# Two-layer hybrid trunk: router matmuls in four column groups, ranks tile by tile, one normalisation on GpSimd, low parts behind the packing

## What was changed

- `router(t)`: the padded router weights (32 columns, 20 used) are now stationary; the tokens of a tile move past them. Four k tiles go to four column groups of the array, in two halves, and give four partial sums of 32 rows each, `ps[g*32:(g+1)*32, t, 0:128]`.
- `copy_groups` on ScalarE and `add_groups` on TensorE add the four partial sums and transpose them back with a 0/1 matrix `sum_groups`.
- The padded weights lie where the rotary tables `sin` and `cos` were; GpSimd clears them, and VectorE writes the folded weights in the retention's last step (`fold_columns`) instead of at the fold.
- Both halves of tile 1's transpose are separated; the first one goes ahead of tile 0's router.
- `rank_rows` and `choose` run for one tile at a time; the softmax's maximum and difference come behind the scan, its sums behind the first windows.
- Tile 1 is normalised on GpSimd, ahead of its `places`, not on VectorE.
- Both `gather_low` come behind the packing; the gather multiplies both high parts first, then both low parts.
- ScalarE reads the first place just ahead of its first window.

```diff
             def mixture(L, used):
-                for t in range(TT):
-                    if t == 1:
-                        transpose_z(L, 1)
-                    for k in range(KT):
-                        if k % 4 == 0:
-                            pe.wait_ge(zT_ready, 4 * L + 2 * t + k // 4 + 1)
-                        last = mm(ps[:, t, 0:NR], zT[:, k, t * P:(t + 1) * P],
-                                  w_router[:, L, k, :], start=(k == 0), stop=(k == KT - 1))
-                    last.then_inc(logits_ps, 1)
+                def router(t):
+                    for half in range(2):
+                        pe.wait_ge(zT_ready, 4 * L + 2 * t + half + 1)
+                        for g in range(4):
+                            k = 4 * half + g
+                            last = mm(ps[g * COLS:(g + 1) * COLS, t, 0:P], w_columns[L][:, k, :],
+                                      zT[:, k, t * P:(t + 1) * P], start=(half == 0), stop=(half == 1))
+                    last.then_inc(group_ps, 1)
+                def add_groups(t):
+                    pe.wait_ge(groups_copied, of_layers + TT * L + t + 1)
+                    mm(ps[:, t, S:S + NR], group_sums[:, t, :], sum_groups[:, :], start=True, stop=True)\
+                        .then_inc(logits_ps, 1)
+                pe.wait_ge(fold_done, 3)
+                transpose_z_half(L, 1, 0)
+                router(0)
+                transpose_z_half(L, 1, 1)
+                add_groups(0)
+                router(1)
+                add_groups(1)
                 pe.wait_ge(tri_ready, 1)
                 keep_busy(3, 12)
...
             def gather(L):
                     product(k, 0, 0)
-                pe.wait_ge(x_low, TT * L + 1)
+                pe.wait_ge(packed_ready, TT * L + 2)
+                pe.wait_ge(x_high, TT * L + 2)
+                for k in range(KT):
+                    product(k, 0, 1)
+                pe.wait_ge(x_low, TT * L + 2)
                 for k in range(KT):
                     product(k, 1, 0)
-                pe.wait_ge(packed_ready, TT * L + 2)
-                pe.wait_ge(x_high, TT * L + 2)
-                pe.wait_ge(x_low, TT * L + 2)
-                for k in range(KT):
-                    product(k, 0, 1)
                     product(k, 1, 1).then_inc(gather_ps, 1)
...
+            def copy_groups(L, t):
+                act.wait_ge(group_ps, of_layers + TT * L + t + 1)
+                af(group_sums[:, t, :], ps[:, t, 0:P], ACT.Copy).then_inc(groups_copied, 1)
...
-                for t in range(TT):
-                    copy_zT(L, t)
...
+                copy_zT_half(L, 0, 0)
+                copy_zT_half(L, 0, 1)
+                gather_high(L, 0)
+                copy_zT_half(L, 1, 0)
+                copy_groups(L, 0)
+                copy_zT_half(L, 1, 1)
+                copy_groups(L, 1)
+                gather_high(L, 1)
...
+            def fold_columns():
+                dve.wait_ge(fold_done, 1)
+                dve.wait_ge(pool_const, 5)
+                for L in range(2):
+                    stt(w_columns[L][:, :, 0:NR], fold_sum[:, 1, L:L + 1, :].to_broadcast([P, KT, NR]), -1.0 / D,
+                        w_router[:, L, :, :], ALU.mult, ALU.add).then_inc(fold_done, 1)
...
+                def choose(t):
+                    dve.wait_ge(ln_rstd, 4 * L + t + 1)
+                    dve.wait_ge(logits_ps, TT * L + t + 1)
+                    then(stt(logits[:, t, :], ps[:, t, S:S + NR], rstd[:, t:t + 1], b_router[:, L, :],
+                             ALU.mult, ALU.add))
+                    rank_rows(t)
+                    then(ts(of_group[:, t, :], r_rank[:, t, 0:G], 0.0, None, ALU.is_equal))
+                    return stt(chosen[:, t, :].rearrange("p (g e) -> p g e", g=G),
+                               r_rank[:, t, G:NR].rearrange("p (g e) -> p g e", g=G), 1.5,
+                               of_group[:, t, :].unsqueeze(2).to_broadcast([P, G, E]), ALU.is_lt, ALU.mult)
+                then(choose(0))
+                choose(1).then_inc(chosen_ready, 1)
...
                 pack(0)
                 pack(1)
+                gather_low(L, 0)
                 gather_low(L, 1)
...
+            def normalise(L, t):                     # GpSimd, tile 1
+                pool.wait_ge(z_ready, 4 * L + 4)
+                pool.wait_ge(ln_rstd, 4 * L + t + 1)
+                pool.wait_ge(xn_ready, TT * L + 1)
+                nc.gpsimd.tensor_scalar(x_tok[:, t, :], z[:, t, :], mean_var[:, t, 0:1], rstd[:, t:t + 1],
+                                        ALU.subtract, ALU.mult).then_inc(xn_ready, 1)
```

More of the change, by code:

```diff
@@ L57 @@
 NE = G * E
+COLS = 32
 SLOTS = 64
@@ L175, in build @@
         logits = sb("logits", [P, TT, NR])
+        sum_groups = sb("sum_groups", [P, NR])
+        w_columns = tuple(of[:, 0:S].rearrange("p (k n) -> p k n", k=KT) for of in (sin, cos))
+        assert KT * COLS == S and P // COLS == 4
         ln_cols = sb("ln_cols", [P, 8, KT])
@@ L243, in build @@
             xsT, o = carve(work, o, 2, KT, P)
+            group_sums = carve(work, o, TT, P)[0]
             silu_a, o = carve(work, o, FF)
@@ L373, in build @@
         oT_ready = sem("oT_ready")
+        group_ps, groups_copied, of_layers = yT_ps, yT_high, 2 * HR
         M = [{n: sem(f"{n}{L}") for n in (
@@ L744, in output_tail, with transpose_z_half @@
                     last.then_inc(mix_done, 1)
+            def transpose_z_half(L, t, half):
+                pe.wait_ge(z_ready, 4 * L + 2 * t + half + 1)
+                for j in range(4):
+                    k = 4 * half + j
+                    last = nc.tensor.transpose(ps[:, 4 + 2 * t + half, j * P:(j + 1) * P],
+                                               z[:, t, k * P:(k + 1) * P], ident)
+                last.then_inc(xT_ps, 1)
             def transpose_z(L, t):
                 for half in range(2):
[L749 to L754, removed]
+                    transpose_z_half(L, t, half)
             def transpose_x(t, half):
@@ L1220, in _, with copy_zT_half, gather_high @@
                     yT_high_part(HR - 1)
[L1222 to L1227, removed]
+            def copy_zT_half(L, t, half):
+                act.wait_ge(xT_ps, 4 * 2 * L + 2 * t + half + 1)
+                af(zT[:, 4 * half:4 * half + 4, t * P:(t + 1) * P],
+                   ps[:, 4 + 2 * t + half, :].rearrange("p (k n) -> p k n", n=P), ACT.Copy)\
+                    .then_inc(zT_ready, 1)
+            def copy_groups(L, t):
+                act.wait_ge(group_ps, of_layers + TT * L + t + 1)
+                af(group_sums[:, t, :], ps[:, t, 0:P], ACT.Copy).then_inc(groups_copied, 1)
+            def gather_high(L, t):
+                act.wait_ge(xn_ready, TT * L + t + 1)
+                act.wait_ge(mix_done, 4 * L + 4)
+                af(x_parts[:, 0, t, :], x_tok[:, t, :], ACT.Copy).then_inc(x_high, 1)
             def copy_xT(t):
@@ L1259, in mixture @@
                 m = M[L]
-                for t in range(TT):
-                    copy_zT(L, t)
-                    act.wait_ge(xn_ready, TT * L + t + 1)
-                    act.wait_ge(mix_done, 4 * L + 4)
-                    af(x_parts[:, 0, t, :], x_tok[:, t, :], ACT.Copy).then_inc(x_high, 1)
+                copy_zT_half(L, 0, 0)
[5 more added lines that the diff above has]
+                copy_groups(L, 1)
                 if L == 0:
@@ L1285, in first_of @@
                     return act.value_load(first_place[0:1, 2 * i + 1:2 * i + 2], min_val=0, max_val=PACKED)
-                act.wait_ge(rounds_ready, L + 1)
-                at = first_of(0)
                 for half in range(2):
@@ L1297, in mixture @@
                     act.wait_ge(places_ready, 3 * L + 3)
+                    if half == 0:
+                        act.wait_ge(rounds_ready, L + 1)
+                        at = first_of(0)
                     window(0, half, at)
@@ L1490, in constants @@
                    own_column[:, 0:PAIRS].unsqueeze(2).unsqueeze(2).to_broadcast([P, PAIRS, 2, NE]), ALU.is_equal)
+                nc.vector.tensor_reduce(sum_groups[:, :], ident.rearrange("p (g r) -> p r g", r=COLS)[:, 0:NR, :],
+                                        AX.X, ALU.add)
                 nc.vector.tensor_copy(spread[:, 0:P], ident).then_inc(ident_ready, 1)
@@ L1514, in fold_sums_in @@
                 then(last)
+                tt(b_router[:, :, :], b_router[:, :, :], fold_sum[:, 0, :, :], ALU.add).then_inc(fold_done, 1)
+            def fold_columns():
+                dve.wait_ge(fold_done, 1)
+                dve.wait_ge(pool_const, 5)
                 for L in range(2):
-                    stt(w_router[:, L, :, :], fold_sum[:, 1, L:L + 1, :].to_broadcast([P, KT, NR]), -1.0 / D,
-                        w_router[:, L, :, :], ALU.mult, ALU.add)
-                tt(b_router[:, :, :], b_router[:, :, :], fold_sum[:, 0, :, :], ALU.add).then_inc(fold_done, 1)
```

(54 more changed lines are left out.)

## The computation

```python
x = layer_norm(DEEPNORM_ALPHA * x + mix, ln_gain[i, 0], ln_bias[i, 0])
...
group_logits = t @ w_group + b_group                 # 4 groups
g_sel = argmax(group_logits)                         # top-1 group
exp_logits = (t @ w_router + b_router).reshape(-1, 4, 4)
top_val, top_idx = lax.top_k(exp_logits[g_sel], 2)   # top-2 experts in it
combine = one_hot(g_sel) * g_gate * expert_w         # softmax weights
for gi in range(4):
    h = einsum('td,edf->tef', t, w_in[gi])           # 1024 -> 512
    a, u = split(h, 2)
    out += einsum('tef,efd->td', silu(a) * u * combine[:, gi], w_out[gi])
```

## Baseline

| what | us |
|---|---|
| median of three runs | 547.39 (547.19 to 550.02) |
| profiled execution: its own time | 548.16 |
| profiled execution: its span | 546.2 |
| PE busy | 521.0 (95%) |
| VectorE (DVE) busy | 292.0 (53%) |
| ScalarE (ACT) busy | 203.4 (37%) |
| GpSimd (POOL) busy | 52.2 (10%) |
| PE share of the chain that ended last | 80% |
| HBM read | 152.00 MB, 280 GB/s over the span |

### One profiled run, no edit

The page is one execution under the profiler, slowest core; times in us unless marked ns, Lnnn a source line. Parts: engine busy times, 40 slices in busy tenths (PEclk is TensorE's granted clock), DMA queues, the critical chain, the costliest instruction groups (busy, mean ns, idle before and its releaser), DMA issues.

```text
span 546.2 us, 7377 instructions
## 1 busy us (share of the span) xinstructions
PE 521.0 (95%) x2697; PEld 337.7 (62%) x2697; DVE 292.0 (53%) x542; ACT 203.4 (37%) x353; POOL 52.2 (10%) x60
## 2 busy tenths in 40 slices
PE   8999999999999998999999998999997999999992
PEld 4899789789777887543334336776686543334330
DVE  2877767648638468722232218799768523232226
ACT  3563344353335345522111114457643332111112
POOL 0300000000000003061000005000003061000001
PEclk9999999999999998999999999999998999999997
DMA  8999644544443567499999999996360499999952
GB/s 286 403 416 419 241 127 156 212 154 155 154 155 90 220 215 295 152 422 421 422 420 422 421 421 308 241 325 260 89 220 1 169 423 421 419 422 421 422 230 77
DMA packets 23317, 153.53 MB, mean 281 GB/s; under 512 B 2977, under 2 KB 3265, under 8 KB 5361
## 3 DMA queue, kind: packets, MB, share of 16 engines
q1 hardware_dynamic: 21808, 145.62, 69.8%
q0 software_dynamic: 1040, 6.26, 3.1%
q10 hardware_dynamic: 432, 1.18, 0.7%
HBM read 152.00 MB, written 1.05 MB: 280 GB/s over the span
## 4 chain that ended last, share of the span: by engine, by line
PE 80%; DMA 8%; DVE 7%; issue 2%; ACT 2%; DVEq 0%; ACTq 0%
PE ps L848 18%; PE ps L652 14%; PE ps L589 8%; PE ps L870 8%; DMA ring_high<-in_w_moe_in 7%; PE ps L718 5%; PE ps L881 4%; PE ps L955 4%; PE ps L729 3%; PE ps L773 3%; PE ps L1039 2%; PE ps L801 1%; PE ps L626 1%; PE ps L621 1%; DVE z L1660 1%
## 5 line engine op out<-in xcount | busy, mean ns | idle before, releaser
L1427 DVE TENSOR_TENSOR ret_parts<-ring_low,ret_parts 128x1024 fp32r<-128x1024 f32 x61 | 74.5, 1224 | 62.8 <-ACT ret_parts L1144 62.7
L1144 ACT ACTIVATE ret_parts<-ring_low 128x1024 fp32r<-128x1024 f32 x61 | 64.5, 1059 | 93.5 <-PE ps L652 50.6
L848 PE MATMUL ps<-ring_low,moe_work 128*64 128x512 f32 x320 | 78.5, 594 | 1.0 <-DMA ring_low<-in_w_moe_in 1.0
L652 PE MATMUL ps<-ret_parts 128*128 128x512 f32 x336 | 78.8, 394 | 0.0
L652 PEld LDWEIGHTS ps<-ret_parts 128*128 128x128 f32 x336 | 62.9, 188 | 14.0 <-issue 1.0
L1847 DVE TENSOR_TENSOR moe_parts<-ps,moe_parts 128x512 fp32r<-128x512 f32 x32 | 22.1, 692 | 75.3 <-ACT moe_parts L1314 75.3
L1314 ACT ACTIVATE moe_parts<-ps 128x512 fp32r<-128x512 f32 x32 | 19.1, 597 | 108.3 <-PE ps L870 108.3
L870 PE MATMUL ps<-ring_low,moe_work 128*64 128x512 f32 x224 | 58.4, 598 | 0.0
L848 PEld LDWEIGHTS ps<-ring_low,moe_work 128*64 128x64 f32 x320 | 25.0, 137 | 45.4 <-issue 44.6
L848 PE MATMUL ps<-ring_high,moe_work 128*64 128x512 f32 x176 | 49.5, 593 | 0.9 <-DMA ring_high<-in_w_moe_in 0.9
L589 PE MATMUL ps<-ret_parts 128*128 128x256 f32 x384 | 46.7, 283 | 0.0
(11 more groups left out here) (247 smaller groups left out, 654.1 us busy)
## 6 DMA issues: line engine op xcount, KB each, us to landing
ring_low<-in_w_moe_in SPq DMA_DIRECT2D x40, 1024.0 KB, 13.4
ring_low<-in_w_moe_out SPq DMA_DIRECT2D x28, 1024.0 KB, 12.7
ring_low<-in_w_ret_in SPq DMA_DIRECT2D x22, 1024.0 KB, 12.0
ring_high<-in_w_moe_in SPq DMA_DIRECT2D x22, 1024.0 KB, 15.2
ring_low<-in_w_ret_out SPq DMA_DIRECT2D x8, 1024.0 KB, 4.9
ln_rows<-in_ln_rows POOLq DMA_DIRECT2D x4, 1024.0 KB, 13.0
ring_low<-in_w_swa_in SPq DMA_DIRECT2D x4, 1024.0 KB, 21.4
ring_high<-in_w_swa_out SPq DMA_DIRECT2D x6, 512.0 KB, 30.4
```

Source lines behind the costliest of these rows:

```text
L652: last = mm(ps[:, vg_bank(h, j, t), :], xT_parts[:, a, 2 * i + k, t * P:(t + 1) * P], w[:, b, k, :], start=(i == 0 and k == 0 and n == 0), ...
L848: last = mm(ps[e * SLOTS:(e + 1) * SLOTS, 4 + i % 2, :], xsT[:, i % 2, half * KT // 2 + k, e * SLOTS:(e + 1) * SLOTS], w[e][:, k, :], star ...
L1144: af(w_parts[:, p % SPLIT_BUFS, 0, :], ring_low[:, u % RET_RING, p % 2 * PIECE:(p % 2 + 1) * PIECE], ACT.Copy).then_inc(w_high, 1)
L1427: tt(w_parts[:, b, 1, :], ring_low[:, u % RET_RING, p % 2 * PIECE:(p % 2 + 1) * PIECE], w_parts[:, b, 0, :].bitcast(F32), ALU.subtract).th ...
```

## Timing with the edit

Slower: a run takes 0.9% more time than it did.

The changed kernel took 553.68 us (553.31 to 554.30, four runs) against 547.74 us of the kernel before (547.19 to 550.02, four runs): a ratio of 1.009 by the record, 95% interval 1.007 to 1.0111 (the quotient of the two medians is 1.011; the ratios below are the record's too and differ from such quotients by up to 0.2%). The profiled execution has a span of 551.8 us against 546.2 us.

The account below looks back on a forecast made before the run. The prediction took the path from last projection matmul to gather, where TensorE waits for VectorE's ranks and packing, as the bound. About 1.5 us earlier per layer, 2.9 us for two: 547.4 - 2.9 = 544.5 us, range 542.3 to 546.8 us.

Parts of the forecast that it names:

- Where the path runs: Between a layer's last projection matmul and the gather: each microsecond the gather starts earlier comes off the end, once per layer.
- The router in four column groups: Second router pass of layer 0: four column groups cut it from 2.08 us to about 0.6 us.
- The scan and the gather 1.5 us earlier in each layer: Behind the router: the scan of chosen experts starts about 1.5 us earlier, and the gather with it; two layers give 2.9 us.
- Tile 1's logits: Behind the router: about 1.2 us earlier, as tile 1's transposes no longer wait for tile 0's router.
- GpSimd makes its places in time: Ahead of the gather: GpSimd normalises first, about 2 us, and still has its places when needed; this just fits.
- the sentence on the slower side: GpSimd, sharing memory with VectorE, delivers places and second high part 3 us later per layer, both gathers in the dip: 551.9 us.
- The clock, one dip more or less of 1.4 us: At the gathers, 7.53 or 8.89 us before: a dip may hit both (gain 1.5 us) or neither (4.3 us).

## Looking back

### Why the prediction was wrong

The main cause of the slower kernel is that GpSimd's work now runs beside the instructions of VectorE that rank the tokens and build the packing matrix, on the path, and stops them. In the changed kernel one ranking instruction takes 1.12 us for tile 0, beside GpSimd, and 0.24 us for tile 1, the scan of the chosen experts 1.03 instead of 0.23 us, the first packing instruction 0.95 instead of 0.54 us: 2.1 us in each layer. With GpSimd kept quiet there (most of tile 1's normalisation left out, its other two jobs, the table of places and a clearing, moved) the gather started 2.1 us earlier in each layer, and the ratio to the kernel before fell from 1.009 to 0.998.

Point by point:

- **Where the path runs: right.** The path is projection, router, ranks, packing, gather, experts, and the forecast said that each microsecond by which the gather moves comes off, or is added to, the end. The first expert matmul moved by 2.83 and 2.20 us in the two layers, together 5.0 us, and the span by 5.6 us.
- **The router in four column groups, about 0.6 us: right.** The second router pass took 0.65 us instead of 2.08 us.
- **The scan and the gather 1.5 us earlier in each layer: right as to VectorE's own work, lost to the stops.** With GpSimd quiet the scan started 6.0 us behind the last projection matmul instead of 7.5 us, and the gather 8.7 us instead of 10.3 us (layer 0) and 10.2 us (layer 1). Tile 1's logits were added up 1.3 us earlier in the changed kernel, as forecast, but VectorE took them 5.03 us behind the projection, no earlier than before (4.98 us), since a stop of 0.9 us had held it at tile 0. In the changed kernel the gather started at 10.8 us, 0.5 us (layer 0) and 0.7 us (layer 1) later than before.
- **GpSimd makes its places in time though it "now normalises first, about 2 us, which just fits": this step failed.** The 2 us were an estimate without a row, and the normalisation took 3.85 us on GpSimd, where VectorE had needed 0.81 us. The places were still in time: they were ready at 215.34, the packing took them at 216.40. What failed is the thought that lateness was GpSimd's only price: the stops of VectorE, 2.1 us in each layer, stood nowhere in the sum. I had counted the sharing of memory as a reason for late places, in the sentence on the slower side, and not as stops of VectorE itself. The trace of the kernel before had a hint, in the other direction: GpSimd's `pow` took 1.46 us for tile 1, beside a VectorE subtraction, and 0.55 us for tile 0. The Trainium skill, page "SBUF — State Buffer", section "Who interferes with whom", says that a VectorE instruction with two inputs from SBUF contends with a GpSimd instruction that reads SBUF; the trace agrees, as the scan (two inputs, 1.03 us) ended 0.08 us behind the instruction that makes the places.
- **The clock, one dip more or less of 1.4 us: mis-sized.** The dip is a stretch in which TensorE is granted 1.2 instead of 2.4 GHz. It grew from 3.4 to 6.8 us in each layer, and it fell on both gathers, which took 9.27 and 10.04 us instead of 7.53 and 8.89 us: 2.9 us more, where the forecast allowed 1.4 us. TensorE had idled 3.04 us ahead of the matmuls that follow the scan, against 0.31 us (layer 0) and 1.55 us (layer 1) before, as the short router left it with nothing to do and VectorE's stops prolonged the wait. With 28 instead of 12 filling matmuls and nothing else changed, the profiled execution had a low stretch of 3.4 us in layer 0 and none in layer 1, and the ratio fell to 1.0046. The length is not fixed by the idle stretch alone: with ScalarE's read put back alone, 3.05 us of idleness in layer 1 were followed by 3.4 us at the low clock. The Trainium skill, page "TensorE: Matmul & The Clock Gate", section "HAM oscillation — how this bites in real kernels", ties the low clock to gaps in TensorE's work; the trace of the changed kernel agrees, where the low stretch of layer 0 began 2.8 us after the last matmul. In the kernel before, layer 0's began at 212.4 us although TensorE had been without a matmul for only 0.25 us in the two microseconds ahead of it.
- **ScalarE's read of its first place, from memory into a register: overlooked.** It now stands between the last gather copy and ScalarE's half of the window; the first expert matmul came 0.59 us (layer 0) and 0.39 us (layer 1) later behind the gather than before. With the read alone put back the gap closed in both layers; the ratio was 1.0075, which the scatter of the clock does not let one tell from 1.009.

The sum for the two layers: stops 4.17 us (the gathers' starts in the changed kernel against those with GpSimd quiet), clock 2.89 us, read 0.98 us, less the 1.57 and 1.44 us by which the gathers started earlier with GpSimd quiet, makes 5.03 us, which is what the first expert matmuls moved by. With GpSimd quiet, the read put back and 20 filling matmuls the kernel took 544.09 us, ratio 0.9933. That shows that the earlier start that was forecast, 3.0 us for two layers, is there once the three costs are gone. It does not show that the changed kernel could have had it: most of a normalisation was left out, and some 1.4 us of the gain came from a low stretch that the kernel before has and the filling took away.

Putting the normalisation back on VectorE alone gave nothing (ratio 1.0079, interval 1.0053 to 1.0105): VectorE's ranks started 0.9 us later, and the places and the clearing, now earlier, stopped two instructions of tile 0's ranks by 0.6 us each. Before the change the places were made (211.48 to 212.98 us) while VectorE normalised and then waited for tile 1's logits, and the clearing (212.93 to 214.72 us) ran beside ranking instructions that it did not hold, and ended 0.1 us ahead of `of_group` (214.82), a kind that it holds. Starting the ranks earlier took that shelter away, so part of the cost belongs to the reordering and not to the moved instruction. The move alone, in the kernel before, gave a ratio of 1.0144: there the clearing did meet `of_group` in layer 1, which took 2.73 instead of 0.17 us.

### What to carry to other kernels

Work moved to an idle engine is free only if the two engines don't stop each other: look in the trace for twins, the same instruction with and without the other engine beside it, and count the excess on the path. When work of TensorE is made shorter, look at what its idle stretch does to the clock of the work behind it. A register read is on the path if it stands behind the last wait instead of ahead of it.

### What the runs showed of the hardware that was not expected

- GpSimd needed 3.85 us for a two-step arithmetic instruction with one input of 128x1024 float32, VectorE 0.81 us in the kernel before: 4.8 times as long.
- The stop does not last as long as the GpSimd instruction. Beside the 3.85 us normalisation, which began at 210.19, `r_same` at 210.41 was held until about 211.3, and every later VectorE instruction up to 214.04, those with two inputs from on-chip memory among them, took its usual 0.17 or 0.24 us. The Trainium skill, page "SBUF — State Buffer", section "SBUF: two separate sides", says that whichever of the two starts first holds the shared ports for its whole instruction and the other waits; that holds here for `places` (1.05 us) and not for the normalisation.
- A clearing that reads nothing also stopped some instructions: with the normalisation back on VectorE `of_group`, a tensor-scalar instruction with one input, took 0.82 instead of 0.17 us beside it and ended with it (213.86 and 213.83), whereas two subtractions of 128x1024 took 2.35 us, whether the clearing ran beside them (with GpSimd kept quiet until the packing was done) or not.
- An instruction that is held is not let in between two of GpSimd's: with the normalisation moved to GpSimd alone, `of_group` stood for 2.73 us in layer 1, through the places (422.82 to 423.87) and the clearing (423.81 to 425.61).
- The stop works both ways: GpSimd's `pow` took 1.46 us beside a VectorE subtraction, in the kernel before, and 0.55 us in the changed kernel, where VectorE was idle as it started.
- The kernel with GpSimd's move alone had a low clock from about 418.3 to 432.0 us in layer 1, the longest of all profiled executions, and it began 0.7 us into the second router pass; why it held on that long was not tested.
